# x1 turned by products with a diagonal of its inverse root, and three weight splits moved, in a decoder layer on eight cores

**Profile.** The page is one execution under the profiler, slowest core; times in us unless marked ns, Lnnn a source line. Parts: engine busy times, 40 slices in busy tenths (PEclk is TensorE's granted clock), DMA queues, the critical chain, the costliest instruction groups (busy, mean ns, idle before and its releaser), DMA issues.

```text
span 402.4 us, 5060 instructions; the slowest of 8 cores (399.5 to 402.4 us)
## 1 busy us (share of the span) xinstructions
PE 367.0 (91%) x1886; PEld 292.7 (73%) x1886; DVE 280.7 (70%) x380; ACT 213.4 (53%) x307; POOL 37.4 (9%) x48
## 2 busy tenths in 40 slices
PE   0795899998899999999999999989969999999993
PEld 0564577775578888889888887767848888888882
DVE  3645353694204489975799639988868889888874
ACT  3644232340001255857542239878369898797852
POOL 1220000056022231000000000011010000000000
PEclk9987999999999999999999999999997999999998
DMA  7999566247997069999889965799999999999801
GB/s 194 328 345 334 168 212 215 99 127 242 276 290 268 2 185 285 345 334 335 305 260 347 347 213 154 223 289 333 329 344 327 335 331 332 347 317 329 293 2 52
DMA packets 29058, 104.53 MB, mean 260 GB/s; under 512 B 3493, under 2 KB 3625, under 8 KB 28906
## 3 DMA queue, kind: packets, MB, share of 16 engines
q1 hardware_dynamic: 28522, 102.83, 79.0%
q0 software_dynamic: 368, 1.31, 1.0%
q10 hardware_dynamic: 144, 0.07, 0.1%
HBM read 103.67 MB, written 0.52 MB: 259 GB/s over the span
## 4 chain that ended last, share of the span: by engine, by line
PE 51%; issue 26%; DVE 11%; DMA 6%; ACT 2%; SPq 1%; POOL 1%; POOLq 0%; DVEq 0%; ACTq 0%
PE bank L1082 15%; PE bank L1083 14%; PE bank L1084 14%; DVE wsplit L718 6%; PE bank L1292 4%; DMA keys_stage<-mod_in 3%; DMA stage<-mod_in 3%; PE bank L1117 1%; PE bank L1135 1%; DVE bank L949 1%; DVE ut L718 1%; SPq L421 1%; PE bank L1106 1%; DVE z L968 1%; PE bank L1125 1%
## 5 line engine op out<-in xcount | busy, mean ns | idle before, releaser
L484 ACT ACTIVATE wsplit<-stage 128x1024 fp32r<-128x1024 f32 x60 | 62.4, 1061 | 79.6 <-PE bank L1084 45.4
L718 DVE TENSOR_TENSOR wsplit<-stage,wsplit 128x1024 fp32r<-128x1024 f32 x60 | 74.2, 1276 | 16.8 <-ACT wsplit L484 16.8
L1082 PE MATMUL bank<-xt,wsplit 128*128 128x512 f32 x128 | 53.3, 416 | 4.4 <-DVE xt L718 4.2
L1083 PE MATMUL bank<-xt,wsplit 128*128 128x512 f32 x128 | 51.1, 399 | 0.0
L1084 PE MATMUL bank<-xt,wsplit 128*128 128x512 f32 x128 | 50.9, 398 | 0.0
L718 DVE TENSOR_TENSOR wsplit<-mlp_stage,wsplit 128x1024 fp32r<-128x1024 f32 x32 | 37.4, 1219 | 6.4 <-ACT wsplit L484 6.3
L1082 PEld LDWEIGHTS bank<-xt,wsplit 128*128 128x128 f32 x128 | 24.6, 192 | 14.0 <-issue 3.7
L484 ACT ACTIVATE wsplit<-mlp_stage 128x1024 fp32r<-128x1024 f32 x32 | 31.6, 1058 | 0.0
L1082 PE MATMUL bank<-wsplit,h2t 128*128 128x512 f32 x64 | 26.6, 415 | 2.6 <-DVE h2t L718 2.6
L1084 PEld LDWEIGHTS bank<-xt,wsplit 128*128 128x128 f32 x128 | 24.7, 193 | 5.6
L1083 PEld LDWEIGHTS bank<-xt,wsplit 128*128 128x128 f32 x128 | 24.8, 194 | 4.5
(11 more groups left out here) (177 smaller groups left out, 743.7 us busy)
## 6 DMA issues: line engine op xcount, KB each, us to landing
stage<-weights_in SPq DMA_DIRECT2D x60, 512.0 KB, 10.1
stage<-mod_in SPq DMA_DIRECT2D x32, 512.0 KB, 9.0
mlp_stage<-weights_in SPq DMA_DIRECT2D x32, 512.0 KB, 11.7
rows_stage<-weights_in SPq DMA_DIRECT2D x15, 512.0 KB, 11.0
stage<-xtok_in SPq DMA_DIRECT2D x11, 512.0 KB, 11.1
zt_stage<-weights_in SPq DMA_DIRECT2D x8, 512.0 KB, 10.5
x_stage<-weights_in SPq DMA_DIRECT2D x7, 512.0 KB, 10.8
keys_stage<-mod_in SPq DMA_DIRECT2D x6, 512.0 KB, 12.7
```

The lines of the kernel that those rows point to most:

```text
L484: act.activation(split_part(s, 0), staged_unit(p), ACT.Copy).then_inc(hi_made, 1)
L718: return v.tensor_tensor(into, value, high.bitcast(F32), ALU.subtract)
L1082: mm(into, stationary(0), moving(0), start=start, stop=False)
L1083: mm(into, stationary(0), moving(1), start=False, stop=False)
```

**Timings so far.**

- median of 3 runs: 405.07 us (403.47 to 407.12)
- the profiled execution: 404.29 us
- span of its slowest core, shown by the profile: 402.4 us (all cores 399.5 to 402.4)
- TensorE matmuls busy: 367.0 us, 91% of the span
- VectorE busy: 280.7 us, 70%
- ScalarE busy: 213.4 us, 53%
- GpSimd busy: 37.4 us, 9%
- DMA: 104.53 MB, mean 260 GB/s

**Computes.**

```python
def rms_norm(x, g):
    return x * lax.rsqrt(jnp.mean(x * x, axis=-1, keepdims=True) + 1e-6) * g

def squared_relu_mlp(h, w1, w2):
    return jnp.square(jax.nn.relu(h @ w1)) @ w2

mod = silu(c) @ ada_w + ada_b
sh1, sc1, gt1, sh2, sc2, gt2 = jnp.split(mod, 6)
h = rms_norm(x, norm_mix_g) * (1.0 + sc1) + sh1
y = retention(h, ret_w_in, ret_w_out)
x = x + (1.0 + gt1) * y                              # x1
h = rms_norm(x, norm_mlp_g) * (1.0 + sc2) + sh2      # h2
x = x + (1.0 + gt2) * squared_relu_mlp(h, mlp_w1, mlp_w2)
return rms_norm(x, final_norm_g)
```

**Change tried.** x1 is no longer scaled before it is turned. VectorE multiplies the identity by the column of inverse roots, which gives a diagonal matrix `diag`, and TensorE multiplies each chunk of x1 (as the stationary operand) by it: the product is the chunk transposed and scaled. These are float32 matmuls in place of `nc.tensor.transpose`. The two ScalarE copies that wrote the scaled x1 are gone. The high and low splits of units W_MLP and W_MLP + 1 stand ahead of x1 on both engines; those of W_MLP + 2 stand behind the third chunk of h2 on ScalarE and behind the fourth `h2_made` and the third `h2_low` on VectorE. `diag` takes a part of the padding beside `rowsum`, so no other tile moves.

```diff
--- before.py
+++ after.py
@@ -220,7 +220,8 @@
             with ExitStack() as first:
                 rowsum = sb("rowsum", [P, HALF], into=first)
 
-                sb("rowsum_pad", [P, HALF], into=first)
+                diag = sb("diag", [P, P], into=first)
+                sb("rowsum_pad", [P, HALF - P], into=first)
                 gt2_sum = sb("gt2_sum", [P, D], into=first)
             relu = sb("relu", [P, D], into=b_late)
             hid = sb("hid", [P, D], into=b_late)
@@ -293,7 +294,7 @@
         zt_done, zt_hi, zt_read = sem("zt_done"), sem("zt_hi"), sem("zt_read")
         y_done, y2_done = sem("y_done"), sem("y2_done")
         y_gated, x1_made, x1_squared, x1_sum, x1_scale = sem("y_gated"), sem("x1_made"), sem("x1_squared"), sem("x1_sum"), sem("x1_scale")
-        x1n_made, h2_turned, h2_made, h2_hi, h2_read = sem("x1n_made"), sem("h2_turned"), [sem("h2_made_dve"), sem("h2_made_act")], sem("h2_hi"), sem("h2_read")
+        diag_made, h2_turned, h2_made, h2_hi, h2_read = sem("diag_made"), sem("h2_turned"), [sem("h2_made_dve"), sem("h2_made_act")], sem("h2_hi"), sem("h2_read")
         relu_made, hid_made, hid_turned, hid_hi, hid_read = sem("relu_made"), sem("hid_made"), sem("hid_turned"), sem("hid_hi"), sem("hid_read")
         y2_gated, x2_made, x2_squared, x2_sum, x2_scale, out_made = (sem("y2_gated"), sem("x2_made"), sem("x2_squared"),
                                                                    sem("x2_sum"), sem("x2_scale"), [sem("out_made_dve"), sem("out_made_act")])
@@ -647,16 +648,10 @@
             weights_hi(W_OUT + 7, VT - 7)
 
 
+            weights_hi(W_MLP, 2)
             for n in range(2):
                 act.wait_ge(x1_made, n + 1)
                 act.activation(x1n[:, half(n)], x1[:, half(n)], ACT.Square, accum_out=x_sq[:, 0, n:n + 1]).then_inc(x1_squared, 1)
-                if n == 0:
-                    weights_hi(W_MLP, 1)
-            weights_hi(W_MLP + 1, 1)
-            for n in range(2):
-                act.wait_ge(x1_scale, 1)
-                act.activation(x1n[:, half(n)], x1[:, half(n)], ACT.Copy, scale=x_sq[:, 0, 3:4]).then_inc(x1n_made, 1)
-            weights_hi(W_MLP + 2, 1)
             act.wait_ge(mods2_done, 3)
             def h2_high(j):
                 act.wait_ge(h2_made[j // 4], j % 4 + 1)
@@ -665,6 +660,8 @@
 
             for j in range(4):
                 h2_high(j)
+                if j == 2:
+                    weights_hi(W_MLP + 2, 1)
                 act.wait_ge(h2_turned, 2)
                 act.activation(h2_whole[:, chunk(4 + j)], bank[H2_BANKS[1]][:, chunk(j)], ACT.Identity,
                                scale=gains[:, 1, 4 + j:5 + j], bias=shifts[:, 1, 4 + j:5 + j]).then_inc(h2_made[1], 1)
@@ -996,6 +993,7 @@
             dve.wait_ge(mods2_done, 1)
             v.tensor_tensor(gains[:, 1, :], gains[:, 1, :], gain32[:, 1, :], ALU.mult).then_inc(mods2_done, 1)
             weights_lo(W_OUT + 7, VT - 7)
+            weights_lo(W_MLP, 2)
 
 
             dve.wait_ge(row_read, 1)
@@ -1015,11 +1013,11 @@
                     .then_inc(sum_sem, 1)
 
             row_rms(0, x1_squared, x1_sum)
-            weights_lo(W_MLP, 1)
 
             dve.wait_ge(mod_cols_done, 2)
             v.tensor_tensor(shifts[:, 1, :], bank[SH2_BANK][:, 0:KT], adab[SH2], ALU.add).then_inc(mods2_done, 1)
-            weights_lo(W_MLP + 1, 2)
+            dve.wait_ge(x1_scale, 1)
+            v.tensor_scalar(diag[:, :], ident[:, :], x_sq[:, 0, 3:4], None, ALU.mult).then_inc(diag_made, 1)
 
             dve.wait_ge(mods2_done, 3)
             dve.wait_ge(h2_turned, 1)
@@ -1033,6 +1031,7 @@
                                 shifts[:, 1, j:j + 1], ALU.mult, ALU.add).then_inc(h2_made[0], 1)
                 if j:
                     h2_low(j - 1)
+            weights_lo(W_MLP + 2, 1)
             for j in range(3, KT):
                 h2_low(j)
 
@@ -1353,10 +1352,10 @@
             mod_row(gt2_sum, (5, 2))
 
 
+            pe.wait_ge(diag_made, 1)
             for n in range(2):
-                pe.wait_ge(x1n_made, n + 1)
                 for i in range(4):
-                    last = nc.tensor.transpose(bank[H2_BANKS[n]][:, chunk(i)], x1n[:, chunk(4 * n + i)], ident[:, :])
+                    last = mm(bank[H2_BANKS[n]][:, chunk(i)], x1[:, chunk(4 * n + i)], diag[:, :], start=True, stop=True)
                 last.then_inc(h2_turned, 1)
 
             def turn_hidden(b):
```

**Predicted.** A serial chain around the second norm, not engine throughput, was taken as the bound. TensorE starting 2.1 us earlier gains 2.1 at low clock, or 3.1 with clock up (2.7 back, 1.7 waits); expected 2.6: 402.5 us, range 400.8 to 404.5.

**Outcome.** Run time went down by 0.65%.

The changed kernel takes 402.19 us (median of 8 runs, 400.85 to 404.11) where the one before takes 405.07; the ratio to the kernel before is 0.9935, 95% interval 0.9909 to 0.9961. The profiled execution took 401.74 us, with a span of 399.7 us on the slowest core.

The account below looks back on a forecast made before the run.

Parts of the forecast that it names:

- if TensorE's clock is low again at the head of the MLP: First 5.8 us of the MLP: granted clock stays 0.50, TensorE needs 2.56 us a unit, splits in time; gain 2.1 us.
- case with the clock up: Start of the MLP: shorter idle time keeps the clock up, giving back about 2.7 us, waits take 1.7; gain 3.1 us.
- 2.7: First 5.8 us of the MLP: about 2.7 us given back if TensorE's clock stays up instead of 0.50.
- VectorE held back h2: Second norm, before: transposes end at 299.24, but VectorE splits the third MLP unit (1.23 us), so h2 starts only at 300.65.
- the diagonal as a source of the gain: Second norm: ScalarE's 1.34 us scaling goes; diagonal 0.2 us, four products 0.9, eight 1.8; h2 begun at 298.5.
- the inverse root: Second norm: root ready at 297.19 before; with the change VectorE makes the diagonal at 297.2.
- the waits between the first units: Start of the MLP: splits delay the third unit to h2's start + 4.2, the fourth to + 7.0; waits take 1.7 us.
- no cost ahead of x1: Before the norm: early splits make x1's first half 1.2 us later, but its second waits for the last product at 293.2.
- nothing taken back behind: MLP after the norm: TensorE busy without a break, weights staged far ahead, so DMA doesn't take the gain back.
- not slower: First MLP units: waits lowering the clock again would make a loss of 4 us, 409; slower by over 1% given 0.05.

**Why the prediction was right, and which of its terms were mis-sized.**

**Outcome.** Forecast were 402.5 us and a gain of 2.6, halfway between 2.1 (if TensorE's clock is low again at the head of the MLP) and 3.1 (if it stays up). Measured were 402.19 us, 2.88 less than before between the medians, and a ratio of 0.9935 (0.9909 to 0.9961), which is a gain of 1.6 to 3.7 us; the device time alone does not tell the two cases apart. The main cause of the gain is that the splits of the first three MLP weight units no longer stand on VectorE and ScalarE between the sum of squares of x1 and h2. With the splits moved alone, and x1 scaled on ScalarE and transposed as before, the last MLP matmul came 98.39 us after the start of the mixer's last matmul (all "+" times count from there); with the full change at +98.54; before at +101.80 (means over the cores). The whole gain of some 3.3 us is there without the diagonal.

**Where the 3.26 us come from.** The first MLP matmul starts 2.75 us earlier (at +6.29, not +9.04). With the clock kept up, the stretch from the first to the last MLP matmul would shrink by 1.44 (92.76 to 91.32, measured on the kernel before with unused products on TensorE in its idle time), but more waits for weight splits give back 0.93 of it (91.32 to 92.25). 2.75 + 1.44 - 0.93 = 3.26. The device time fell by somewhat less; it is that of the slowest core of each run, and cores reach the norm up to 3.5 us apart.

**Right in part by luck.** The prediction's case with the clock up was a start 2.1 us earlier and 1.0 from the clock, the waits taken off (2.7 - 1.7). The start came 2.75 us earlier and the stretch behind it took only 0.51 us less. Two terms were wrong by 0.65 and 0.5 us, in opposite directions, and the forecast lay between two cases of which one came.

**Right: VectorE held back h2.** The prediction said that the transposes were over before VectorE was through with the third unit's split, for which h2 had to wait. With the diagonal alone and the splits left in place, h2 waited for VectorE's two splits (2.35 us) and the MLP began only 0.99 us earlier. Not said was why VectorE was so late before: it sat idle for 1.57 us ahead of that split, until ScalarE had written the high part, which it did only behind its two copies of x1. So the copies did cost something before, by what was queued behind them; with the splits out of the way that is gone as well.

**Wrong: the diagonal as a source of the gain.** The prediction listed the removed ScalarE copies beside the split, as if both mattered. From the end of the root to h2 it takes 1.57 us with copies and transposes (splits moved alone) and 1.65 us with the diagonal, where 1.3 were forecast. The diagonal's products were put at 0.9 us for four and 1.8 for eight; all eight took 2.05, the diagonal 0.29 and not 0.2, and h2 followed 1.27 us behind the first product. So the diagonal buys nothing once the splits are out of the way.

**Missed: the inverse root.** It was taken as fixed at 1.47 us. It is 0.56 us when no VectorE split runs at the same time: 0.91 us of gain that the prediction did not have. With one VectorE split put back under it, the root took 1.47 us on all eight cores; with a ScalarE split under it, 0.56. This is why h2 began at +5.10 and not at the forecast +5.7, in spite of the slower products. The first 17 steps from one MLP matmul to the next hold no wait in the kernel before. There they took 6.74 us on the slowest core, the one at 0.50 throughout, and 6.13 on the mean of the eight; with the clock kept up by unused products they took 3.98. So 2.7 is right for that one core (2.76), and the mean is 2.15. That the clock depends on TensorE's idle time was shown on the kernel before: four unused products in its two gaps of 1.27 and 2.60 us brought the clock to 1.00 while the MLP started at the same +9.04. The Trainium skill, TensorE: Matmul & The Clock Gate, Part 1, has the clock follow how busy the array has been recently; this agrees.

**Right: the waits between the first units.** The third unit was put at h2's start + 4.2 and the fourth at + 7.0, with waits of 1.7 us in all. Measured were + 4.38 and + 7.03. Instead of the normal spacing of 0.23 us TensorE made gaps that are longer by 0.33 and 1.19, 1.52 in all; with the slower step behind each of them the first 20 steps took 6.37 us, 1.71 more than the 4.66 that they take at full clock without a wait. What was not seen is how cheaply half of it goes: with ScalarE's split of the third unit moved from between the h2 chunks to behind the squares, where ScalarE was idle, the last MLP matmul came at +97.59, another 0.95 us earlier. That kernel took 0.9899 of the time of before (0.9869 to 0.9929), an interval that overlaps that of the change, so its lead is shown by the traces and not by the device times.

**Right: no cost ahead of x1, and nothing taken back behind.** The two early splits delay the first half of x1 by 1.0 us (1.2 were forecast), and the second half starts 0.43 us behind the start of the mixer's last matmul in both kernels. From the 21st MLP matmul to the last it takes 85.95 us before and 85.88 after. **Also right: not slower.** The waits of 1.5 us did not bring the clock down again: it was 1.00 over the whole MLP on all eight cores.

The parts of this change do not add up: the diagonal alone saves 2.57 us and the splits alone 3.41, but both together 3.26. Each shortens the same wait of h2 (the MLP starts 0.99 and 2.82 us earlier, and 2.75 with both), and each leaves so little idle time on TensorE that the clock stays up, which can be won only once.

**What to carry to other kernels.**

In a short serial chain, look first at what else each engine has queued between two steps of it, and move that work to where the engine waits anyway; making the steps themselves cheaper may bring nothing. Price an operation of GpSimd by what VectorE does at the same time, and price a chain that leaves TensorE idle by the clock at which TensorE comes back, over all cores and not one.

**What the runs showed of the hardware.**

- GpSimd's power of one column, 128x1, takes 0.56 us, and 1.47 with a VectorE subtraction of two SBUF tiles (128x1024, 1.22 us) started 0.17 us ahead of it; a ScalarE copy of the same size over it (1.04 us) changes nothing.
- Idle times of 1.27 and 2.60 us on TensorE with 1.27 us of transposes between them brought the granted clock down to 0.50 to 0.75 over the first 5.8 us that followed; idle times of 0.84 and 1.27 us with 2.05 us of products between them (diagonal alone, four cores) left it at 1.00.
- Eight 128x128 float32 products are 16 passes and take 2.05 us; eight float32 transposes take 1.27.
